# Twelve silu gates moved from the merge steps into the prompt's attention

## The chip, the cores and the metric

The kernel runs on one core of one Trainium2 chip. The metric is the device time of one execution in microseconds. Engine names are those of the profile: PE is TensorE (PEld its weight loads), DVE is VectorE, ACT is ScalarE, POOL is GpSimd, SP is SyncE.

## The reference, cut to what matters

One layer is computed for a prompt of 512 tokens and for eight sample tokens, each of the eight with its own cached past. Three branches (nsa, fox, mem) each give 512 features; each is multiplied by silu of its own projection of the normalised input, projected to 1024 features, weighted by a sigmoid gate and summed.

```python
br = jnp.stack([o_nsa * jax.nn.silu(nsilu), o_fox * jax.nn.silu(fsilu), o_mem * jax.nn.silu(msilu)], axis=2)
z = jnp.einsum('btkw,kwd->btkd', br, w_branch)
g = jax.nn.sigmoid(bgate.reshape(B, T, N_BRANCH, D_MODEL))
merged = jnp.sum(g * z, axis=2)
return _rmsnorm(jnp.einsum('btd,de->bte', merged, w_out), g_post)
```

## The kernel before, in words

The stages follow one another: caches are compressed, inputs projected, then `prompt(k)` does the prompt's attention, then `sample_and_merge(k)` does the eight sample tokens and, between their steps, the prompt's merge. Each engine has its own program, written out by hand in order, and waits on semaphores.

`prompt` works on 56 units: 16 of fox, 32 of nsa (slc and win), 8 of mem. A set of fox or nsa is four units with t = 0 to 3, a unit being a 128-row block of queries for two heads against (t+1)·128 keys. In its turn for unit u, PE does `scores(u+2)` (line L1231 and, for the mask, L1239), then `values` of a set that has just ended (L1263 or L1270, into one of two `o_bank`s), then `turn(u)`, the transposes (L1250). DVE does `maximum(u+2)` (L1288), `normalise(u+1)`, `place(u)` (copies its half of the transposed block, L1305) and, for odd groups, `result_out` into `k.oT` (L1310). ACT does `exponential(u+2)` (L1332), `place(u)` for the other half (L1339) and `result_out` for even groups. `turn(u)` waits for both halves of `place(u-1)`. SP only sends outputs (`outs`) here.

`sample_and_merge` has eight steps b = 0 to 7. In a step PE spreads queries (L1596), does `small_values(b-1)` (L1645, L1648), `turn_sums(b-2)` (L1658, L1660), the page values of token b-1 (L1610), and the three statistics products of the softmax (L1619, L1622, L1625). DVE copies the sums (L1959), scores pages (L1895, L1897) and the small caches (L1881, L1885), takes maxima (L1925, the last of four being the one over 264 columns) and goes on to the softmax. POOL gathers the selected rows `d_slc` in 16 indirect DMAs (L1561), which wait for `small_values(b-1)`, because there is one buffer. The first step has no page values.

Between these pieces, in nine slots of a step, stands the merge. Its items: for each of 36 projections (12 silu, 24 sigmoid) two halves of 260 columns (L1577, eight weight blocks each, so 16 PE instructions), and for each of the 24 sigmoid ones also a branch product (L1585). `Plan.FIRST` and `Plan.LATER` say how many items each slot takes: 19 in step 0 and 11 in each later one, 96 in all. A silu item is evicted by ACT (L1784, L1786, L1787) and multiplied into `k.oT` by DVE (L1830); a sigmoid one is merged by DVE in L1839 and L1842.

Of the kernel before, what the change touches and what calls it, by code (L numbers as in the profile page):

```python
# [1148 lines left out]
def prompt(k):  # L1149
# [38 lines left out]
    with ExitStack() as cx:  # L1188
# [21 lines left out]
        def result(u):  # L1210
            name, c = GROUPS[u.group]
            return k.oT[:, PLACE[name] + c, :]
# [4 lines left out]
        with nc.Block() as block:  # L1217
            @block.sync
            def _(sp):
                for dst, src in outs:  # L1220
                    sp.dma_start(dst, src).then_inc(out_done, 16)
                sp.wait_ge(out_done, 16 * len(outs))

            @block.tensor
            def _(te):
# [27 lines left out]
                def values(u):  # L1253
# [31 lines left out]
            def _(ve):  # L1285
# [29 lines left out]
                for u in units:  # L1315
                    if u.no + 2 < U:
                        maximum(units[u.no + 2])
                    if u.no + 1 < U:
                        normalise(units[u.no + 1])
                    place(u)  # L1320
                    if u.no and ends_group(units[u.no - 1]):
                        result_out(units[u.no - 1])
                result_out(units[-1])

            @block.scalar
            def _(sc):
# [14 lines left out]
                def result_out(u):  # L1341
                    if u.group % 2 == 0:
                        sc.wait_ge(o_done, u.set_no + 1)
                        nc.scalar.activation(result(u), o_bank[0][:, :], ACT.Copy).then_inc(o_out[0], 1)
# [3 lines left out]
                for u in units:  # L1348
                    if u.no + 2 < U:
                        exponential(units[u.no + 2])  # L1350
                    place(u)
                    if u.no and ends_group(units[u.no - 1]):
                        result_out(units[u.no - 1])
                result_out(units[-1])
# [6 lines left out]
class Plan:  # L1361


    FIRST = (2, 3, 2, 2, 2, 3, 2, 2, 1)
    LATER = (1, 2, 1, 1, 1, 2, 1, 1, 1)
    SILU, GATE = 12, 3 * DC
    ITEMS = 2 * SILU + 3 * GATE
# [7 lines left out]
    @classmethod  # L1375
    def part(cls, item):

        if item < 2 * cls.SILU:
            return item // 2, item % 2
        return cls.SILU + (item - 2 * cls.SILU) // 3, (item - 2 * cls.SILU) % 3  # L1380
# [7 lines left out]
    @classmethod  # L1388
    def products(cls, items):

        return items // 2 if items <= 2 * cls.SILU else cls.SILU + (items - 2 * cls.SILU) // 3


def sample_and_merge(k):
# [9 lines left out]
    SILU, GATE = Plan.SILU, Plan.GATE  # L1404
    LASTB = NB - 1
    with ExitStack() as cx:
# [26 lines left out]
        silu_s, gate_s = sb("e_silu_s", [P, SILU, NB]), sb("e_gate_s", [P, GATE, NB])  # L1433
# [58 lines left out]
        with nc.Block() as block:  # L1492
# [74 lines left out]
            def _(te):  # L1567
                def merge_item(item):
# [11 lines left out]
                    else:  # L1580
                        n = product - SILU
                        te.wait_ge(wb_in[n % 2], 16 * (n // 2 + 1))
                        te.wait_ge(e_free, product if n else 4)
# [177 lines left out]
            def _(sc):  # L1761
                def load_gate(product):

                    if product < SILU:
                        at = (C_NSILU, C_FSILU, C_MSILU)[product // 4] + (product % 4) * P
                    else:
                        d, b = (product - SILU) // 3, (product - SILU) % 3
                        at = C_BGATE + b * D + d * P
# [6 lines left out]
                def merge_item(item):  # L1775
# [4 lines left out]
                    func, own = (ACT.Silu, silu_s[:, product, :]) if product < SILU else (ACT.Sigmoid, gate_s[:, product - SILU, :])  # L1780
# [4 lines left out]
                    else:  # L1785
                        nc.scalar.activation(own, gate_bank[n % 2][:, T - TH:TH], func)  # L1786
                        nc.scalar.activation(e[product % 2][:, TH:T], gate_bank[n % 2][:, 0:T - TH], func).then_inc(g_out, 1)  # L1787
                        if product + WR < SILU + GATE:
                            load_gate(product + WR)
                        if product >= SILU and product - SILU + 1 < GATE:  # L1790
                            after(sc, z_done, product - SILU)
                            load_branch(product - SILU + 1)
# [28 lines left out]
            def _(ve):  # L1821
# [5 lines left out]
                def merge_product(product):  # L1827
                    ve.wait_ge(g_out, 2 * product + 2)
                    if product < SILU:
                        nc.vector.tensor_tensor(k.oT[:, product, :], e[product % 2], k.oT[:, product, :], ALU.mult).then_inc(e_free, 1)  # L1830
                        return
                    n = product - SILU
# [217 lines left out]
                for b, own in enumerate((sn[:, 0], k.of[:, :, :], k.om[:, :, :])):  # L2050
                    nc.vector.tensor_tensor(br_s[:, 4 * b:4 * b + 4, :], silu_s[:, 4 * b:4 * b + 4, :], own, ALU.mult).then_inc(br_s_done, 1)
# [22 lines left out]
def hybrid_step(nc, x_prompt, x_sample, cache_nsa_cmp, cache_nsa_slc, state_nsa_win, cache_fox_kv, cache_fox_logf,  # L2074
# [56 lines left out]
    with ExitStack() as cx:  # L2131
# [28 lines left out]
        k.of, k.om = sb("of", [P, 4, NB]), sb("om", [P, MH, NB])  # L2160
        k.sfe = sb("sfe", [P, EARLY, PAGES, H])
# [51 lines left out]
```

## Time and profile before

| what | value |
|---|---|
| times of three runs | 1462.05, 1466.52, 1468.99 us |
| median | 1466.52 us |
| span of the profiled execution | 1455.1 us |
| instructions | 27566 |
| PE busy | 1237.1 us (85%) |
| DVE busy | 801.4 us (55%) |
| ACT busy | 247.7 us (17%) |
| POOL busy | 171.8 us (12%) |

The profiled execution has a span, from its first instruction to its last; its own device time is not listed beside it. The median of the three timed runs lies 11.4 us above that span. Matmuls are pipelined, so PE's busy share says little by itself; its waits say more. PEclk is the share of TensorE's clock that was granted: 1.00 is 2.4 GHz and 0.50 is 1.2 GHz.

### The profile page before, as it was taken

Reading aid. Unit: us, or ns where it says so; the run is one execution under the profiler, and the core shown is the slowest. Engines: PE = TensorE matmul, PEld = TensorE weight load, DVE = VectorE, ACT = ScalarE, POOL = GpSimd, SP = SyncE. Lnnn points to the kernel's source line nnn. Section 1 sums busy time; section 2 is a strip of 40 time slices with the busy share of each in tenths; the row PEclk is TensorE's granted clock in tenths of the full one; section 3 lists DMA queues with packets and bytes.
Section 4 is the critical chain, followed back from the end, with each engine's and each line's share of the span. In section 5 each row is a group of like instructions: output and inputs, shape, how many; then the busy total and the mean of one; then the engine's idle time right before and its main releaser. Section 6 shows DMA issues by size and latency. Waiting matters only on the chain. (4 is left out here: it accounts for less than half of the span.)

```text
span 1455.1 us, 27566 instructions
## 1 busy us (share of the span) xinstructions
PE 1237.1 (85%) x10063; PEld 854.5 (59%) x10063; DVE 801.4 (55%) x1186; ACT 247.7 (17%) x694; POOL 171.8 (12%) x153
## 2 busy tenths in 40 slices
PE   0888987999998588998888997989796979797995
PEld 0788876886887464555546864546353645454331
DVE  1335340398999942456664366485757586725023
ACT  0011151112111201335441121010101010100113
POOL 0000000110000000000004051405050505040000
PEclk9999998999999765999899998989998999998898
DMA  8897604377888715000009369698978688776840
GB/s 225 247 300 238 228 13 145 95 239 237 276 273 292 199 23 232 15 1 1 0 1 315 97 185 309 212 303 261 314 228 286 221 296 276 233 224 209 282 191 30
DMA packets 206021, 282.08 MB, mean 194 GB/s; under 512 B 21933, under 2 KB 126918, under 8 KB 205438
## 3 DMA queue, kind: packets, MB, share of 16 engines
q1 hardware_dynamic: 110078, 202.47, 41.6%
q10 hardware_dynamic: 89376, 60.01, 14.3%
q0 software_dynamic: 6432, 17.83, 3.8%
q8 instruction: 80, 1.31, 0.4%
q14 instruction: 55, 0.45, 0.1%
HBM read 273.32 MB, written 11.11 MB: 195 GB/s over the span
## 5 line engine op out<-in xcount | busy, mean ns | idle before, releaser
L1577 PE MATMUL bank<-xnT,e_wg 128*128 128x260 f32 x1152 | 276.5, 398 | 0.9 <-DMA e_wg<-in_w_in 0.9
L1577 PEld LDWEIGHTS bank<-xnT,e_wg 128*128 128x128 f32 x1152 | 224.5, 198 | 77.9 <-issue 30.7
L581 PE MATMUL score_banks<-xnT,oT 128*128 128x260 f32 (+1 forms) x864 | 198.0, 387 | 9.3 <-DMA oT<-in_w_in 9.3
L1561 POOL DMA_INDIRECT d_slc<-in_cache_nsa_slc,selrow x128 | 152.4, 1191 | 387.9 <-PE score_banks L1648 343.9
L581 PEld LDWEIGHTS score_banks<-xnT,oT 128*128 128x128 f32 (+1 forms) x864 | 162.1, 190 | 39.6 <-DMA oT<-in_w_in 9.6
L257 PE MATMUL score_banks<-c_cols,c_w 64*64 64x64 f32 (+1 forms) x4096 | 130.6, 223 | 56.4 <-DVE c_cols L296 39.9
L257 PEld LDWEIGHTS score_banks<-c_cols,c_w 64*64 64x64 f32 x4096 | 127.0, 139 | 60.2 <-issue 59.9
L1585 PE MATMUL bank<-oT,e_wb 128*128 128x512 f32 x192 | 101.3, 677 | 21.6 <-DVE cst L1839 12.3
L296 DVE COPY c_cols<-oT 128x1024 f32<-128x1024 f32 x48 | 49.1, 1149 | 100.2 <-DMA oT<-in_cache_nsa_cmp 100.2
L1610 PE MATMUL bank<-d_vpage,d_pf 128*8 128x512 f32 x512 | 81.3, 648 | 17.7 <-DMA d_vpage<-in_cache_fox_kv 17.7
L1585 PEld LDWEIGHTS bank<-oT,e_wb 128*128 128x128 f32 x192 | 40.3, 218 | 82.5 <-issue 82.3
L1288 DVE TENSOR_REDUCE f_nm<-score_banks 128x2 f32<-128x512 f32 (+3 forms) x56 | 45.0, 803 | 73.8 <-PE score_banks L1239 72.9
L1784 ACT ACTIVATE cst<-bank 128x260 f32<-128x260 f32 x36 | 14.0, 388 | 308.9 <-PE bank L1577 308.9
L1895 DVE TENSOR_TENSOR d_kpage<-d_kpage,d_qrow 128x2048 f32<-128x2048 f32 x24 | 54.8, 2284 | 3.8 <-DMA d_kpage<-in_cache_fox_kv 3.7
L1885 DVE TENSOR_REDUCE d_ss<-d_kpage 128x16 f32<-128x1024 f32 (+1 forms) x32 | 56.1, 1754 | 1.1
L1897 DVE TENSOR_REDUCE sfe<-d_kpage 128x32 f32<-128x2048 f32 x24 | 54.9, 2286 | 0.8
L1332 ACT ACTIVATE mnT<-score_banks,f_nm 128x256 f32<-128x256 f32 (+3 forms) x76 | 38.8, 516 | 77.9 <-DVE f_nm L1288 77.9
L741 DVE TENSOR_TENSOR mt<-mt,p_qrow 128x1024 f32<-128x1024 f32 x40 | 48.9, 1223 | 2.7 <-DMA mt<-in_cache_fox_kv 2.7
L743 DVE TENSOR_REDUCE sfe<-mt 128x16 f32<-128x1024 f32 x40 | 48.8, 1220 | 1.4
L743 DVE TENSOR_REDUCE sfe<-oT 128x16 f32<-128x1024 f32 x40 | 48.8, 1220 | 1.4
L1231 PE MATMUL score_banks<-fm 64*128 64x128 f32 (+3 forms) x192 | 45.1, 551 | 5.2 <-PEq L2107 5.2
L741 DVE TENSOR_TENSOR oT<-oT,p_qrow 128x1024 f32<-128x1024 f32 x40 | 49.0, 1225 | 0.6 <-DMA oT<-in_cache_fox_kv 0.6
(368 smaller groups left out, 1422.0 us busy)
## 6 DMA issues: line engine op xcount, KB each, us to landing
d_vpage<-in_cache_fox_kv SPq DMA_DIRECT2D x256, 256.0 KB, 4.5
d_kpage<-in_cache_fox_kv SPq DMA_DIRECT2D x96, 256.0 KB, 5.6
oT<-in_cache_fox_kv SPq DMA_DIRECT2D x80, 256.0 KB, 3.9
mt<-in_cache_fox_kv SPq DMA_DIRECT2D x80, 256.0 KB, 3.7
e_wg<-in_w_in ACTq DMA_DIRECT2D x36, 512.0 KB, 6.3
oT<-in_cache_nsa_cmp SPq DMA_DIRECT2D x128, 128.0 KB, 3.7
oT<-in_w_in ACTq DMA_DIRECT2D x13, 1024.0 KB, 8.6
oT<-in_cache_nsa_cmp ACTq DMA_DIRECT2D x64, 128.0 KB, 3.6
```

The costliest lines, as they stand in the source:

```text
L257: last = nc.tensor.matmul(hp[s][half][rows, v, 0:n], w1[rows, v, d, :], cols[s][rows, v, d, 0:n], start=d == 0, stop=d == HD - 1)
L296: nc.vector.tensor_copy(dst, src).then_inc(page_free[slot], 1)
L581: last = nc.tensor.matmul(pj[ch.n % 2][i][0:ch.w, 0:NM if ch.mem else TH], w[:, c, ch.off:ch.off + ch.w], rhs, start=c == 0, stop=c == DC - 1)
L741: nc.vector.tensor_tensor(slot, slot, qrow[b % 2][:, :].unsqueeze(1).to_broadcast([P, KR, BRW]), ALU.mult).then_inc(k_times, 1)
L743: nc.vector.tensor_reduce(k.sfe[:, b, g * KR:(g + 1) * KR, :], slot.rearrange("p n (h d) -> p n h d", h=H), AX, ALU.add).then_inc(k_free, 1)
L1561: nc.gpsimd.indirect_dma_start(out=slc[:, n, :], out_offset=None, in_=k.cache_slc, in_offset=bass.IndirectOffsetOnAxis(ap=k.selrow[:, at:a ...
L1577: last = nc.tensor.matmul(gate_bank[n % 2][:, 0:TH], wg[product % WR][:, c, :], k.xnT[:, c, part * TH:(part + 1) * TH], start=c == 0, stop ...
L1585: last = nc.tensor.matmul(z_bank[:, :], wb[n % 2][:, c, :], k.oT[:, (n % 3) * 4 + c, :], start=c == 0, stop=c == 3)
L1610: last = nc.tensor.matmul(fv_bank[part:part + H, :], pf[:, page, :], vpage[:, (n % VG) * KR + i, :], start=g == 0, stop=g == GROUPS - 1)
L1885: nc.vector.tensor_reduce(ss[:, first:first + tiles, g * R:(g + 1) * R].rearrange("p n r -> p r n"), product, AX, ALU.add).then_inc(small_ ...
L1895: nc.vector.tensor_tensor(pages, pages, qrow[:, 0, :].unsqueeze(1).to_broadcast([P, KR, BRW]), ALU.mult).then_inc(k_times, 1)
L1897: nc.vector.tensor_reduce(k.sfe[:, b % EARLY, g * KR:(g + 1) * KR, :], pages.rearrange("p n (h d) -> p n h d", h=H), AX, ALU.add).then_inc ...
```

## The change

The twelve silu projections leave the merge and go into `prompt`. Their 24 halves run on PE as `gate_half(n)`, one in the turn of each odd unit u = 1, 3, ..., 47, after `scores(u+2)` and `values`, ahead of `turn(u)`. The weights are loaded by SP into parts of `k.oT` and `k.fm` that are not in use. ACT takes tanh of half the projection, and DVE forms (tanh + 1)·projection in `k.oT`; the factor 0.5 is applied where the attention's result is multiplied in. So all twelve `result_out` are now on DVE, each with a product in place of a copy, and there is one result bank, the other being the gates'. The merge has 72 items: 11 in step 0, nine in each of steps 1 to 6, seven in step 7.

```diff
-        o_out = [sem(f"f_o_out{i}") for i in range(2)]
+        o_out = sem("f_o_out")
-        pt_bank, o_bank = ps[4:6], ps[6:8]
+        pt_bank, o_bank, gate_bank = ps[4:6], ps[6], ps[7][:, 0:TH]
+        halves_due = lambda u: (u.no // 2,) if u.no % 2 and u.no // 2 < 2 * len(GROUPS) else ()
...
+                for group in range(2):
+                    load_gate(group)
                 for dst, src in outs:
                     sp.dma_start(dst, src).then_inc(out_done, 16)
+                for group in range(2, len(GROUPS)):
+                    sp.wait_ge(gate_done, 2 * (group - 1))
+                    if group == 8:
+                        sp.wait_ge(s_done, 4 * 4)
+                    load_gate(group)
...
-                    bank, done = o_bank[u.group % 2], ends_group(u)
-                    if u.group >= 2 and u.kind != "win":
-                        te.wait_ge(o_out[u.group % 2], u.group // 2)
+                    bank, done = o_bank, ends_group(u)
+                    if u.group and u.kind != "win":
+                        te.wait_ge(o_out, u.group)
...
+                def gate_half(n):
+                    group, part = n // 2, n % 2
+                    if part == 0:
+                        te.wait_ge(w_in[group % 2], 16 * (group // 2 + 1))
+                    after(te, gate_out, n)
+                    for c in range(DC):
+                        last = nc.tensor.matmul(gate_bank, weights(group)[:, c, :], k.xnT[:, c, part * TH:(part + 1) * TH],
+                                                start=c == 0, stop=c == DC - 1)
+                    last.then_inc(gate_done, 1)
...
+                    for n in halves_due(u):
+                        gate_half(n)
                     turn(u)
...
+                def gate_product(n):
+                    group, part = n // 2, n % 2
+                    w = (T - TH) if part else TH
+                    ve.wait_ge(gate_tanh, n + 1)
+                    if part:
+                        nc.vector.scalar_tensor_tensor(out=k.silu_s[:, own(group), :], in0=k.silu_s[:, own(group), :], scalar=1.0,
+                                                       in1=gate_bank[:, w:TH], op0=ALU.add, op1=ALU.mult)
+                    half = k.oT[:, own(group), part * TH:part * TH + w]
+                    nc.vector.scalar_tensor_tensor(out=half, in0=half, scalar=1.0, in1=gate_bank[:, 0:w], op0=ALU.add, op1=ALU.mult).then_inc(gate_out, 1)
...
-                    if u.group % 2:
-                        ve.wait_ge(o_done, u.set_no + 1)
-                        nc.vector.tensor_copy(result(u), o_bank[1][:, :]).then_inc(o_out[1], 1)
+                    ve.wait_ge(o_done, u.set_no + 1)
+                    ve.wait_ge(gate_out, 2 * u.group + 2)
+                    nc.vector.scalar_tensor_tensor(out=result(u), in0=result(u), scalar=0.5, in1=o_bank[:, :], op0=ALU.mult, op1=ALU.mult).then_inc(o_out, 1)
...
+                    for n in halves_due(u):
+                        gate_product(n)
...
+                    sc.wait_ge(gate_done, n + 1)
+                    if part:
+                        nc.scalar.activation(k.silu_s[:, own(group), :], gate_bank[:, w:TH], ACT.Tanh, scale=0.5)
+                    nc.scalar.activation(k.oT[:, own(group), part * TH:part * TH + w], gate_bank[:, 0:w], ACT.Tanh, scale=0.5).then_inc(gate_tanh, 1)
...
                         exponential(units[u.no + 2])
+                    for n in halves_due(u):
+                        gate(n)
                     place(u)
...
-    FIRST = (2, 3, 2, 2, 2, 3, 2, 2, 1)
-    LATER = (1, 2, 1, 1, 1, 2, 1, 1, 1)
-    SILU, GATE = 12, 3 * DC
-    ITEMS = 2 * SILU + 3 * GATE
+    FIRST = (1, 2, 1, 1, 1, 2, 1, 1, 1)
+    LATER = (1, 1, 1, 1, 1, 1, 1, 1, 1)
+    GATE = 3 * DC
+    ITEMS = 3 * GATE
```

In the sample's part, the stored gates `silu_s` of the eight tokens now carry the factor 0.5 where they are used, in one instruction as before.

## Rows read from the trace of the kernel before

**Rows 1.** Busy time by stretch: window, length, then engines, PEclk, DMA share, GB/s.

```profile
552.00:579.00 27.00, 26.66 (x77) 15.39 (x78) 7.74 (x20) 6.26 (x23) 0.00 (x0) 0.50 0.75 291
579.00:743.00 164.00, 146.64 (x823) 88.79 (x824) 97.79 (x264) 70.90 (x233) 0.00 (x0) 0.94 0.02 8
...
766.00:850.00 84.00, 81.22 (x404) 66.57 (x405) 32.97 (x53) 12.91 (x36) 16.89 (x17) 0.96 0.63 191
850.00:1278.00 428.00, 373.72 (x1846) 219.02 (x1845) 284.64 (x355) 40.38 (x100) 118.67 (x96) 0.91 0.81 265
```

**Rows 2.** Chain that ended last, in order of time: start, us, what.

```profile
779.09 15.39 DMA e_wg<-in_w_in
794.53 35.33 PE bank L1577 x160
```

**Rows 3.** Waits of PE, 579 to 743: us in total, times, longest.

```profile
PE bank L1250 <- ACT mt L1339: 8.3, 5, 1.8
PE bank L1250 <- ACT f_pt L1339: 6.5, 4, 1.6
PE bank L1250 <- DVE f_pt L1305: 1.0, 1, 1.0
PE bank L1250 <- DVE mt L1305: 1.0, 1, 1.0
```

**Rows 4.** Busy time by stretch, within the attention, as in group 1.

```profile
613.00:616.40 3.40, 3.40 (x16) 2.63 (x15) 1.84 (x5) 1.58 (x5) 0.00 (x0) 0.50 0.00 0
...
722.20:725.60 3.40, 3.40 (x14) 2.42 (x15) 1.43 (x4) 1.15 (x5) 0.00 (x0) 0.50 0.00 0
```

**Rows 5.** Instructions by line and form: busy, mean ns of one, idle before.

```profile
L1784 ACT ACTIVATE cst<-bank 128x260 f32<-128x260 f32 x36 | 14.0, 388 | 308.9 <-PE bank L1577 308.9
...
L1784 ACT ACT_TABLE_LOAD x7 | 9.0, 1283 | 8.4 <-issue 8.3
```

**Rows 6.** The same for the results and products of DVE.

```profile
L1830 DVE TENSOR_TENSOR oT<-cst,oT 128x512 f32<-128x512 f32 x12 | 8.3, 691 | 45.7 <-ACT cst L1787 45.7
L1310 DVE COPY oT<-bank 128x512 f32<-128x512 f32 x6 | 4.1, 682 | 2.3 <-PE bank L1263 2.3
```

**Rows 7.** Timeline of DVE in step 0: start, us, instruction.

```profile
797.45 2.28 DVE L1881 TENSOR_TENSOR d_kpage<-d_slc,d_ybuf 128x2048 f32<-128x2048 f32 x1
...
825.18 0.62 DVE L1925 TENSOR_REDUCE d_mx<-cst 128x8 f32<-128x264 f32 x1
```

**Rows 8.** Waits of DVE, 850 to 1345: us in total, times, longest.

```profile
DVE d_ybuf L1959 <- PE score_banks L1660: 52.9, 6, 9.2
...
DVE d_kpage L1881 <- DMA d_slc<-in_cache_nsa_slc,selrow: 15.5, 2, 12.1
```

**Rows 9.** Waits of PE, 766 to 1345.

```profile
PE score_banks L1619 <- DVE d_mx L1925: 21.2, 6, 6.9
```

**Rows 10.** Timeline from step 0's end to step 3's start, in order of time.

```profile
849.49 1.10 PE L1596 MATMUL score_banks<-cst 128*128 128x512 f32 x2
...
898.61 0.61 DVE L1925 TENSOR_REDUCE d_mx<-cst 128x8 f32<-128x264 f32 x1
...
922.99 1.49 PE L1596 MATMUL score_banks<-cst 128*128 128x512 f32 x2
...
945.61 1.85 POOL L1561 DMA_INDIRECT d_slc<-in_cache_nsa_slc,selrow  x1 [0.30 <-issue]
...
957.05 2.28 DVE L1881 TENSOR_TENSOR d_kpage<-d_slc,d_ybuf 128x2048 f32<-128x2048 f32 x1
...
972.54 0.61 DVE L1925 TENSOR_REDUCE d_mx<-cst 128x8 f32<-128x264 f32 x1
...
991.35 1.58 PE L1596 MATMUL score_banks<-cst 128*128 128x512 f32 x2
```

**Rows 11.** Timeline of PE at the last step's end.

```profile
1327.76 3.77 PE L1577 MATMUL bank<-xnT,e_wg 128*128 128x260 f32 x16
...
1332.77 3.70 PE L1585 MATMUL bank<-oT,e_wb 128*128 128x512 f32 x8
```

More of the change, by code:

```diff
@@ L1210, in result @@
         def result(u):
-            name, c = GROUPS[u.group]
-            return k.oT[:, PLACE[name] + c, :]
+            return k.oT[:, own(u.group), :]
         def in_bank(u, j):
@@ L1219, in _, with load_gate @@
             def _(sp):
+                def load_gate(group):
+                    product = own(group)
+                    at = (C_NSILU, C_FSILU, C_MSILU)[product // 4] + (product % 4) * P
+                    sp.dma_start(weights(group), k.w_in[:, at:at + P].rearrange("(c p) n -> p c n", p=P)).then_inc(w_in[group % 2], 16)
+                for group in range(2):
+                    load_gate(group)
                 for dst, src in outs:
                     sp.dma_start(dst, src).then_inc(out_done, 16)
+                for group in range(2, len(GROUPS)):
[3 more added lines that the diff above has]
+                    load_gate(group)
                 sp.wait_ge(out_done, 16 * len(outs))
@@ L1339, in place, with gate @@
                     nc.scalar.activation(transposed(u, 1), in_bank(u, 1), ACT.Copy).then_inc(pt_right, 1)
[L1341 to L1344, printed above, removed]
+                def gate(n):
+                    group, part = n // 2, n % 2
+                    w = (T - TH) if part else TH
+                    sc.wait_ge(gate_done, n + 1)
+                    if part:
+                        nc.scalar.activation(k.silu_s[:, own(group), :], gate_bank[:, w:TH], ACT.Tanh, scale=0.5)
+                    nc.scalar.activation(k.oT[:, own(group), part * TH:part * TH + w], gate_bank[:, 0:w], ACT.Tanh, scale=0.5).then_inc(gate_tanh, 1)
                 for u in units[:2]:
@@ L1376, in part @@
     def part(cls, item):
-        if item < 2 * cls.SILU:
-            return item // 2, item % 2
-        return cls.SILU + (item - 2 * cls.SILU) // 3, (item - 2 * cls.SILU) % 3
+        return item // 3, item % 3
     @classmethod
@@ L1389, in products @@
     def products(cls, items):
-        return items // 2 if items <= 2 * cls.SILU else cls.SILU + (items - 2 * cls.SILU) // 3
+        return items // 3
 def sample_and_merge(k):
@@ L1403, in sample_and_merge @@
     WR = 3
-    SILU, GATE = Plan.SILU, Plan.GATE
+    GATE = Plan.GATE
     LASTB = NB - 1
@@ L1580, in merge_item @@
                     else:
-                        n = product - SILU
+                        n = product
                         te.wait_ge(wb_in[n % 2], 16 * (n // 2 + 1))
-                        te.wait_ge(e_free, product if n else 4)
+                        after(te, e_free, n)
                         for c in range(4):
@@ L1779, in merge_item @@
                     n = 2 * product + part
-                    func, own = (ACT.Silu, silu_s[:, product, :]) if product < SILU else (ACT.Sigmoid, gate_s[:, product - SILU, :])
+                    func, own = ACT.Sigmoid, gate_s[:, product, :]
                     sc.wait_ge(g_done, n + 1)
@@ L1787, in merge_item @@
                         nc.scalar.activation(e[product % 2][:, TH:T], gate_bank[n % 2][:, 0:T - TH], func).then_inc(g_out, 1)
[L1788 removed]
+                        if product + WR < GATE:
                             load_gate(product + WR)
[L1790 to L1792 removed]
+                        if product + 1 < GATE:
+                            after(sc, z_done, product)
+                            load_branch(product + 1)
                 def merge_until(b, slot):
@@ L1828, in merge_product @@
                     ve.wait_ge(g_out, 2 * product + 2)
[L1829 to L1832, printed above, removed]
+                    n = product
                     d, b = n // 3, n % 3
```

21 lines of the change are left out of this document (11 added, 10 removed).

## The prediction

> **What bounds the kernel now.** I read the busy time by stretch first, to find the two stages that the change touches, then the waits of PE in each, and last the order of single instructions at the places where work leaves or arrives. The attention runs from 552 to 764, the merge steps from 766 to about 1345 [rows 1]. In the attention PE is busy 146.64 of 164 us, DVE 97.79 and ACT 70.90, and DMA does almost nothing after the outputs have gone (0.02 of the engines' time, 8 GB/s): PE sets the pace [rows 1]. The reader should look at what is missing from 164: PE waits 11 times, about once for every set of units, and always in a transpose (L1250) for a copy by ACT or DVE, 8.3 + 6.5 + 1.0 + 1.0 = 16.8 us in all [rows 3].
>
> The steps are another matter. PE is busy 373.72 of 428 us there, and DVE 284.64 [rows 1], but they take turns: DVE stands for sums that PE makes behind two merge items (52.9 us in six steps, 8.8 each) [rows 8], and later PE stands at the softmax for DVE's maxima (21.2 us in six steps) [rows 9]. So a merge item costs time in the first part of a step and nothing in the part that DVE sets. Only step 0 is filled by PE: five projections take 35.33 us in an unbroken run [rows 2].
>
> **What is added to the attention.** A half is 16 PE instructions; 160 of them take 35.33 us, so one half takes 3.53 us at the full clock [rows 2], and 24 take 84.8 us.
>
> Of this, waits come off. A gate in an odd unit stands right before `turn(u)`. The 11 waits are those of t = 1 units, whose number is odd, and a gate of 3.53 us is longer than the longest wait of 1.8 [rows 3]: while it runs, ACT and DVE finish the copy for which PE stood. I take all 16.8 off; the other bound is nothing, if the wait reappears behind the gate, but ACT and DVE are busy for 43% and 60% of the stretch [rows 1] and only gain time on PE.
>
> The clock also counts. In six stretches of 3.40 us, the first at 613.00 and the last at 722.20, it was at 0.50, the 1.2 GHz level [rows 4]; each costs 1.7 us of PE's work, 10.2 together, and each begins within 4 us of one of the waits. With the waits gone they should go; the bounds are 0 and 10.2, and I take 7. The stretch from 552 to 579 at 0.50 stays as long as it is, since PE is busy for 26.66 of its 27 us already [rows 1].
>
> The Trainium skill (TensorE: Matmul & The Clock Gate, "The HAM clock gate") says that the slow level is the default and that activity lifts it. By that rule the whole 10.2 would come off, 3.2 more than I take; the trace agrees in that low stretches follow waits, but five of the 11 waits have none behind them.
>
> ACT and DVE get more, but beside PE. ACT adds 12 evictions of 260 columns at 388 ns, and as many of 252 and 8, some 11 us [rows 5]; it loses six copies. DVE adds 24 products over about 260 columns, half of a 512-column product of 691 ns each, some 9 us with the short ones, and takes over six results at about 0.69 us, 4 us [rows 6]. That makes 111 of 164 us for DVE and about 80 for ACT, against a PE that needs some 60 more than 164. I cost them at nothing. Were that cover gone, both would be 24 us. The result's product replaces a copy of 682 ns by one of about 691 ns: nothing.
>
> Waits that are new: PE's wait for weights has behind it `turn(u)` and all later units. The first two loads are issued at 552 ahead of the outputs, the next ones two projections, eight units, before their use, with the DMA engines idle; in the merge one late load stood 15.39 us in the chain [rows 2], which is what one miss would cost here. On SP only later gate loads and the last wait for outputs stand behind the new waits. One result bank makes PE wait for DVE's product of the group before; there are at least two units between, and the product takes 0.7 us: nothing. The loads cost the merge's queue nothing; they leave it.
>
> Attention: 84.8 - 16.8 - 7 = **+61**, bounds 57.8 and 84.8, and 68 if only the clock fails.
>
> **What the steps give back.** 24 items leave: eight from step 0, two from each of steps 1 to 6, four from step 7.
>
> Step 0. DVE could start on the gathered rows at 797.45, and its last maximum ended at 825.80 [rows 7]; between, it stood for silu halves. In step 2 the same work, with a page scored (two operations of 2.28) and one merge product, took from 957.05 to 973.15, 16.1 us [rows 10]. Without the page and with one more 0.7-us product that is 12.2: the maxima would end at 809.7, 16.1 earlier. PE has nine items to do until then, 31.8 us from about 770, and keeps up. From the last maximum to the end of `small_values` (the next L1596) step 0 took 23.7, step 1 23.8 and step 2 18.2 us [rows 7, 10]. Step 2 has there the order that every step now gets: two halves, then a branch product in slot 0. I take 20, so 829.7 for 849.5: 20 back, bounds 16 and 21.6.
>
> Slot 1, before DVE's wait of 8.8 us [rows 8], keeps one item of two: 3.53 back per step. But the gather starts from the same point, and in two steps (1 and 7) DVE stands for it, 15.5 us [rows 8]: nothing there. In step 2 the last gather was issued at 945.61, 11.4 us before its rows were used without a wait [rows 10], so 3.53 fits. Five steps: 17.6. The bounds are 0, if the gather lands just in time, and 24.7 for all seven.
>
> Slot 5 also keeps one of two. It lies where DVE runs on and PE stands afterwards [rows 9]: nothing back. If PE were late in every step, it would be 7 x 3.53 = 24.7.
>
> The softmax stretch of steps 1 to 6 lay between 18.2 and 23.8 [rows 10], 21 in the middle. With the order of the short one, and one low stretch of the clock (1.7) because PE stands longer before it, it is 19.9: 6 x 1.1 = 6.6 back, bounds 0 and 16.8.
>
> Step 7 now ends its items in slot 6. The half of 3.77 us before the second statistics product leaves the path; of the branch product of 3.70 behind it only what DVE's softmax doesn't cover [rows 11]. I take 6, bounds 3.7 and 7.4.
>
> Sum: 20 + 17.6 + 6.6 + 6 = **-50.2**. Net +10.8 on a span of 1455.1, or 1465.9; with the 11.4 us by which the median lies above that span, 1477.
>
> **The rivals.**
>
> *The steps return everything (faster).* Slots 1 and 5 both stand on the path: 50.2 + 24.7 = 74.9, net -13.9, 1452.6. For it: PE is busy 87% of these steps [rows 1]. Against: 21.2 us of waits on DVE's maxima [rows 9], which more PE time would not cause. It decides from a return of 68 us on. Chance 0.13.
>
> *An even exchange.* The clock's low stretches all go (57.8), and step 0, the softmax stretches and step 7 return their upper bounds: 21.6 + 17.6 + 16.8 + 7.4 = 63.4. Net -5.6, 1461; what lies between this and the forecast within 7.3 us of no change belongs here. For it: steps with the new order exist and took 18.2 [rows 10]. Against: PE's longer waits. Chance 0.27.
>
> *The gather becomes the wait of every step.* Slot 1 returns nothing: net +28.4, 1495. For it: it is already so in two of seven steps [rows 8]. Against: the 11.4 us [rows 10]. Chance 0.07.
>
> *The clock falls in the steps.* PE does three items and `small_values` in the softmax stretch, 18.2 us at the full clock; were half of that at 1.2 GHz, each of six stretches would be some 9 us longer, less the 1.7 counted: +44, net +55, 1521. Against: it was 0.91 over the steps [rows 1]. Chance 0.03.
>
> *ACT changes tables around each tanh.* 24 times two loads of 1.28 us [rows 5], 62 us, on an engine that the units' copies wait for; with half of it on the path, net +42, 1508. The Trainium skill (ScalarE: Activation LUTs, "Table sets: the hidden batching unit") puts tanh in exp's set, by which it would be 0; no run here has shown it. Chance 0.02.
>
> **How the numbers follow.** The forecast, +10.8, has 0.48; its own range is 1470 to 1486. About 0.5%, 7.3 us, is what a measurement of this kernel can tell from no change. Slower: 0.48 + 0.07 + 0.03 + 0.02 = 0.60; same 0.27; faster 0.13. The range runs from the even exchange to the gather's case, 1460 to 1496, and leaves out the tables, the clock and most of the full return.
>
> **What would show it.** Right: the attention's end moves from 764 to about 825; L1250's waits before 743 fall to under 3 us, the low stretches there to one or two; the maxima of step 0 end some 44 us after the stage's start, not 60; DVE's wait at the sums falls from 8.8 to about 5.3 a step, and PE's wait for the maxima grows from 21.2 to over 40. Wrong: waits of PE for gate weights, table loads beside tanh, a wait of DVE for the gathered rows in more than two steps, or a wait for the maxima that doesn't grow, which would mean that slot 5's items were on the path.

## The result and the profile after

The changed kernel took 1474.18 us (median of 18 runs, 1462.36 to 1481.87), the kernel before, measured beside it, 1467.4 us (18 runs, 1453.29 to 1473.61). The medians lie 6.8 us apart; the measured ratio is 1.0063, 95% interval 1.0042 to 1.0084: 6 to 12 us slower. The forecast was 10.8 us slower, 1477.

Read the two stages first. Busy time by stretch of the changed kernel, columns as in [rows 1]; the attention runs from 563.1 to 826.5, the steps follow.

```profile
563.00:579.00 16.00, 15.87 (x44) 8.78 (x45) 3.51 (x10) 3.23 (x13) 0.00 (x0) 0.52 0.97 342
579.00:803.00 224.00, 224.00 (x1240) 156.44 (x1240) 115.41 (x314) 83.58 (x275) 0.00 (x0) 1.00 0.14 45
...
826.50:910.90 84.40, 73.86 (x301) 47.92 (x302) 45.52 (x62) 8.74 (x21) 30.63 (x28) 0.86 0.66 207
910.90:1361.00 450.10, 362.88 (x1845) 200.99 (x1843) 293.55 (x385) 37.63 (x91) 126.13 (x102) 0.87 0.79 262
```

From 579 to 803 PE is busy for 224.00 of 224 us at a clock of 1.00: no wait and no low stretch is left where there were eleven and six [rows 3, 4]. The low level is seen only at the attention's start, to 578.2, so 15 us and not the 26.5 of [rows 1]. In the steps the clock is lower than before, 0.86 and 0.87 for 0.96 and 0.91.

What was added, as instructions by line: operation and tiles, count, shortest/median/longest in ns, first and last start. The 24 halves of 16 matmuls stand on two lines, by where their weights lie.

```profile
L1297 PE MATMUL bank<-xnT,oT x256: 382/382/385, 580.8 to 728.7; 128*128 128x260 f32 x128
...
L1297 PE MATMUL bank<-xnT,fm x128: 382/382/385, 735.6 to 798.9; 128*128 128x260 f32 x128
...
L1388 ACT ACTIVATE oT<-bank x24: 374/382/388, 584.5 to 799.4; 128x260 f32<-128x260 f32 x12, 128x252 f32<-128x252 f32 x12
```

The attention took 263.4 us for 213.9, and everything behind it 645.1 for 688.9: +49.5 and -43.8. The stages ahead of it, which the change does not touch, took 563.1 for 552.3 in these two executions; a second profile of the kernel before (below) has 560.7 there. So two single profiles differ by 10.8 us before the change begins, as much as the whole effect, and only the two later stages are compared here. That the attention ends at 826.5, where about 825 was forecast, is luck: it began 10.8 us later and grew by 11.5 less.

The steps, waits of PE and then of DVE from 826 to 1363: us in total, times, longest. They answer to [rows 8, 9].

```profile
PE bank L1651 <- DMA d_vpage<-in_cache_fox_kv: 43.2, 11, 6.3
PE score_banks L1660 <- DVE d_mx L1960: 29.4, 7, 5.6
PE bank L1626 <- DVE cst L1874: 11.8, 2, 11.1
PE bank L1626 <- DMA e_wb<-in_w_branch: 7.6, 1, 7.6
```

```profile
DVE d_ybuf L1994 <- PE score_banks L1701: 30.0, 6, 5.8
DVE d_kpage L1916 <- DMA d_slc<-in_cache_nsa_slc,selrow: 25.1, 5, 19.9
...
DVE d_kpage L1930 <- DMA d_kpage<-in_cache_fox_kv: 12.0, 5, 7.3
```

DVE's wait for the sums fell from 8.8 to 5.0 us a step, but it now stands for the gathered rows five times where it had stood twice, 25.1 us for 15.5 (19.9 of it in step 7, 12.1 before). More than two such waits was one of the prediction's signs of being wrong. PE's wait for the maxima grew from 21.2 to 29.4, not to 40; more of its idle time stands in front of V pages.

Step 0 in the timeline of DVE (scores on the gathered rows, last maximum; [rows 7]) and in the chain:

```profile
854.00 2.29 DVE L1916 TENSOR_TENSOR d_kpage<-d_slc,d_ybuf 128x2048 f32<-128x2048 f32 x1
...
869.12 0.62 DVE L1960 TENSOR_REDUCE d_mx<-cst 128x8 f32<-128x264 f32 x1
```

```profile
843.12 17.52 DMA e_wb<-in_w_branch
860.68 5.79 PE bank L1626 x8
```

The maxima end at 869.74, 43.2 us after the stage's start (44 was forecast, 59.6 was before). A branch weight of 17.5 us has taken the place of the unbroken run of projections in the chain [rows 2].

To read the steps one by one, each is cut at three points of the trace: the end of `small_values` of the step before, the start of DVE's first product on gathered rows, the end of the last maximum, the end of its own `small_values`. The table has means over steps 1 to 6 in us, worked out from these starts and ends, with the landing of the step's last gather packet, and steps 0 and 7 whole. The rows below the first three are experiments.

| kernel | to the gathered rows' scores | gather landed | on to the last maximum | softmax stretch | step 0 | step 7 |
|---|---|---|---|---|---|---|
| before | 34.1 | 29.7 | 16.7 | 20.5 | 83.4 | 67.0 |
| before, second profile | 33.5 | 30.4 | 16.7 | 20.5 | 83.4 | 67.0 |
| changed | 31.4 | 30.3 | 16.8 | 20.1 | 67.1 | 58.3 |
| before, item to slot 5 | 31.6 | 31.0 | 17.2 | 22.2 | 83.5 | 74.5 |
| changed, item 5 to 1 | 33.0 | 30.1 | 15.4 | 19.6 | 65.3 | 58.5 |
| changed, item 2 to 1 | 31.2 | 30.5 | 16.8 | 19.6 | 66.1 | 59.0 |
| changed, half gather | 28.4 | 15.9 | 16.8 | 20.3 | 67.0 | 44.8 |
| before, half gather | 33.0 | 13.6 | 16.7 | 19.6 | 84.2 | 55.7 |
| product in the shadow | 31.1 | 30.0 | 15.4 | 18.9 | 65.9 | 57.1 |

### The profile page after: what moved, and what is told of

It is laid out like the page before. It is cut to its first block and busy times, and to the rows that moved or that the text cites. A ratio compares the mean times of both kernels' runs of the same rounds, so it can differ in the third digit from the quotient of the medians.

```text
span 1471.6 us, 27592 instructions
## 1 busy us (share of the span) xinstructions
PE 1230.7 (84%) x10063; PEld 846.5 (58%) x10063; DVE 809.2 (55%) x1216; ACT 245.0 (17%) x687; POOL 177.7 (12%) x153
## 5 line engine op out<-in xcount | busy, mean ns | idle before, releaser
L1618 PE MATMUL bank<-xnT,e_wg 128*128 128x260 f32 x768 | 197.7, 415 | 1.4 <-DMA e_wg<-in_w_in 1.4
L1602 POOL DMA_INDIRECT d_slc<-in_cache_nsa_slc,selrow x128 | 156.6, 1223 | 349.9 <-PE score_banks L1689 304.7
L1618 PEld LDWEIGHTS bank<-xnT,e_wg 128*128 128x128 f32 x768 | 155.9, 207 | 65.8 <-issue 26.5
L257 PEld LDWEIGHTS score_banks<-c_cols,c_w 64*64 64x64 f32 x4096 | 126.7, 139 | 65.6 <-issue 65.5
L1651 PE MATMUL bank<-d_vpage,d_pf 128*8 128x512 f32 x512 | 86.4, 686 | 45.4 <-DMA d_vpage<-in_cache_fox_kv 45.3
L296 DVE COPY c_cols<-oT 128x1024 f32<-128x1024 f32 x48 | 50.2, 1163 | 101.3 <-DMA oT<-in_cache_nsa_cmp 83.8
L1822 ACT ACTIVATE cst<-bank 128x260 f32<-128x260 f32 x24 | 9.3, 387 | 352.6 <-PE bank L1618 352.6
L1930 DVE TENSOR_TENSOR d_kpage<-d_kpage,d_qrow 128x2048 f32<-128x2048 f32 x24 | 54.9, 2286 | 12.1 <-DMA d_kpage<-in_cache_fox_kv 12.0
L1297 PE MATMUL bank<-xnT,oT 128*128 128x260 f32 x256 | 58.8, 383 | 0.0
L1651 PEld LDWEIGHTS bank<-d_vpage,d_pf 128*8 128x8 f32 x512 | 8.8, 89 | 82.8 <-DMA d_vpage<-in_cache_fox_kv 56.0
L1297 PEld LDWEIGHTS bank<-xnT,oT 128*128 128x128 f32 x256 | 47.4, 190 | 6.5
L1916 DVE TENSOR_TENSOR d_kpage<-d_slc,d_ybuf 128x2048 f32<-128x2048 f32 x16 | 36.6, 2287 | 25.1 <-DMA d_slc<-in_cache_nsa_slc,selrow 25.1
```

What stands on the lines that cost most here:

```text
L257: last = nc.tensor.matmul(hp[s][half][rows, v, 0:n], w1[rows, v, d, :], cols[s][rows, v, d, 0:n], start=d == 0, stop=d == HD - 1)
L296: nc.vector.tensor_copy(dst, src).then_inc(page_free[slot], 1)
L1297: last = nc.tensor.matmul(gate_bank, weights(group)[:, c, :], k.xnT[:, c, part * TH:(part + 1) * TH], start=c == 0, stop=c == DC - 1)
L1602: nc.gpsimd.indirect_dma_start(out=slc[:, n, :], out_offset=None, in_=k.cache_slc, in_offset=bass.IndirectOffsetOnAxis(ap=k.selrow[:, at:a ...
L1618: last = nc.tensor.matmul(gate_bank[n % 2][:, 0:TH], wg[product % WR][:, c, :], k.xnT[:, c, part * TH:(part + 1) * TH], start=c == 0, stop ...
L1651: last = nc.tensor.matmul(fv_bank[part:part + H, :], pf[:, page, :], vpage[:, (n % VG) * KR + i, :], start=g == 0, stop=g == GROUPS - 1)
```

## The experiments

**The kernel before, profiled again.** No edit.

> The kernel before once more, for its trace: the profile of the changed kernel shows the attention starting 10.8 us later than the profile of before, in stages that the change doesn't touch, and the clock rising 15 us after the attention's start where it took 26.5 before. If these are variations from execution to execution, this trace differs from the first one of the same kernel in the same places by several us, while attention and merge steps at equal clock stay within 2 us. If they belong to the kernels, this trace repeats the first within 1 us.

It took 1466.43 us (span 1464.6). Attention 219.4 and the rest 684.5, where the first profile has 213.9 and 688.9; the steps agree within about 1 us each, except that steps 5 and 6 were 1.3 and 1.6 shorter. Against this profile the change is +44.0 and -39.4. The low stretches of the attention did not agree, so starts and lengths vary between executions of one kernel. Here, as in the other runs, the time is 1.8 us above the span of the profile; so the first profile of the kernel before, with a span of 1455.1, belongs to an execution of some 1457 us, faster than the three that were timed. Whole attentions by stretch, of the kernel before, of its second profile, and of the changed kernel, one fence each:

```profile
552.30:766.20 213.90, 189.59 (x968) 114.05 (x968) 118.02 (x318) 85.97 (x286) 0.00 (x0) 0.89 0.11 43
```

```profile
560.70:780.10 219.40, 196.49 (x968) 119.30 (x968) 118.06 (x318) 86.30 (x286) 0.00 (x0) 0.86 0.11 42
```

```profile
563.10:826.50 263.40, 256.18 (x1352) 175.09 (x1352) 132.60 (x360) 94.66 (x316) 0.00 (x0) 0.97 0.18 59
```

With two levels, 0.5 and 1, length times clock (taken before it is rounded to two digits) is what the stage would take at the full clock: 190.4 and 188.0 before, 255.9 after. What the clock cost is the rest, half of the time at the low level: 23.5 and 31.4 before, 7.5 after. Behind its start the first profile has six low stretches of 3.4 us, the second three of 10.2 and five of 3.4.

**One eighth of each projection.** In the changed kernel `gate_half` does one of its chunks, so seven eighths of the silu projection are left out.

```
-                    for c in range(DC):
+                    for c in range(1):
...
-                                                 start=c == 0, stop=c == DC - 1)
+                                                 start=True, stop=True)
```

> The changed kernel with one of eight weight blocks in each gate half, so that seven eighths of the silu projections are left out; ACT, DVE, loads and waits are unchanged. Theory: the attention is longer by PE's time for the gates alone. A half then takes 0.44 us in place of 3.53, 74 us less of PE's work, of which some 17 us of waits and 10 of the clock come back: the attention lasts 215 to 225 us (263.4 in the changed kernel, 213.9 before), and the time is 0.972 to 0.980 of before, the return of the steps alone. Rival, that waits on ACT, DVE, the weights or the single result bank lengthen it: the attention stays over 235 us, and the time over 0.985.

1419.16 us, ratio to the kernel before 0.9693 (0.9656 to 0.973), a little beyond the range. The attention went from 263.4 to 220.7 us and the rest stayed (642.8). At the full clock it is 199.6, 9 to 12 us above the two profiles of the kernel before, and the 24 eighths take 10.6. ACT's and DVE's gate work, the loads and the one bank were all still there, at no cost: PE's time alone is what the gates cost the attention, less the waits that a whole half covers. Those were back here, 13.3 us for ACT's copies.

**One item moved between slots 1 and 5, in each kernel.** `LATER` is the number of items in each slot of a later step.

```
-    LATER = (1, 2, 1, 1, 1, 2, 1, 1, 1)     (before)
+    LATER = (1, 1, 1, 1, 1, 3, 1, 1, 1)
...
-    LATER = (1, 1, 1, 1, 1, 1, 1, 1, 1)     (changed)
+    LATER = (1, 2, 1, 1, 1, 0, 1, 1, 1)
```

> The kernel before, with one merge item of each later step moved from slot 1 to slot 5 (slot 1 has one item, slot 5 three); the work is the same. Theory: an item costs time only in slot 1, where DVE waits for the sums behind it, and is free in slot 5, where PE waits afterwards. DVE's wait at the sums falls from 8.8 to about 5.3 us a step, PE's wait for the maxima from 21.2 us to under 10, and the time falls by 8 to 16 us, to about 0.992 of before; less if PE now comes late to the softmax. Rival, that the steps are set by the sum of PE's work: the slot doesn't matter, and the time stays within 3 us of before.

> The changed kernel, with the item of slot 5 of each later step put into slot 1, which has two again; the work is the same. Theory: the return of slot 1 (14 us) is lost again, +10 to +17 us over the changed kernel, some 1.015 of before, and DVE's wait at the sums is back at 8.8 us a step. Rival, that the return of the steps came from fewer items wherever they stand: the time stays within 3 us of the changed kernel, 1.006 of before.

Both theories missed; the time of the second run is that of its rival. The kernel before with the item in slot 5: ratio 1.0049 (1.0021 to 1.0077). Its first stretch fell by 2 us and stopped where the gather lands (31.6, landed 31.0), but the softmax stretch grew by 1.7 and step 7 by 7.5. That does not price a third item in slot 5, because the counts also shift the order of the items. PE now stood 58.3 us for DVE's merges ahead of branch products, where it had stood 21.7, and came to the softmax 2.0 to 3.6 us behind the maxima in steps 2 to 6. Waits of PE in this run:

```profile
PE bank L1585 <- DVE cst L1839: 29.2, 3, 12.4
PE bank L1585 <- DVE mt L1839: 29.1, 3, 12.6
```

The changed kernel with the item in slot 1: 1471.33 us, ratio 1.005 (1.0029 to 1.0071), within the changed kernel's own interval. Its first stretch did grow by 1.6, but the next one shrank by 1.4. The order shifted here too: the branch product went from slot 3 to slot 2, and its merge on DVE (1.4 us) left the stretch behind the gathered rows. The run mixed two edits, so two more take them apart.

**The item from slot 2 to slot 1,** with the branch products where they were.

```
+    LATER = (1, 2, 0, 1, 1, 1, 1, 1, 1)
```

> The changed kernel with one merge item of each later step moved from slot 2 (behind the selected rows' scores) to slot 1 (between the last page scores and the selected rows' scores); the branch products stay at slots 0, 3 and 6, where the earlier shift of an item to slot 1 had moved one of them too. If the seventeen microseconds forecast for slot 1 are real, an item of 3.53 us there delays the selected rows' scores by 2 to 3.5 us in five or six steps, as far as the gather (landed 30 to 31 us after the step's start in the changed kernel) does not hide it: 10 to 14 us slower than the changed kernel, about 1.014 of the kernel before. The rival, that the gather's landing alone sets when the selected rows' scores start: no change, 1.006 of the kernel before.

Ratio 1.0065 (1.0032 to 1.0097): the rival, no change. DVE's wait for the sums grew from 30.0 to 46.0 us, 2.7 in each of six steps, and the scores on the gathered rows began when they had begun (31.2 for 31.4). Slot 1 has room for an item in the changed kernel. The room comes about equally from DVE's waits for gathered rows (25.1 to 17.1) and for K pages (12.0 to 3.4): what lands by DMA sets when these scores begin.

```profile
DVE d_ybuf L1994 <- PE score_banks L1701: 46.0, 6, 9.0
...
DVE d_kpage L1916 <- DMA d_slc<-in_cache_nsa_slc,selrow: 17.1, 2, 16.0
...
DVE d_kpage L1930 <- DMA d_kpage<-in_cache_fox_kv: 3.4, 1, 3.4
```

**The branch product into the gather's shadow.**

```
+    LATER = (1, 1, 2, 1, 1, 0, 1, 1, 1)
```

> The changed kernel with the middle branch product of each later step at slot 2 in place of slot 3, and the item of slot 5 at slot 2 as well. Where the gather limits the step, VectorE waits for the selected rows anyway; its merge of 1.4 us then lies in that wait and not between the selected rows' scores and the maxima. Expected from the run with the item at slot 1, where that stretch fell from 16.7 to 15.4 us: 1.3 us in each of seven steps, 7 to 9 us faster than the changed kernel, about 1.000 of the kernel before. If the merge is no term of that stretch: 1.006, as the changed kernel.

1454.2 us, ratio 0.9947 (0.9925 to 0.9969): faster than expected, and than both kernels. In the timeline of DVE the merge (L1874, L1877) stands ahead of the first product on gathered rows (L1916 on d_slc):

```profile
1038.97 0.68 DVE L1874 TENSOR_TENSOR cst<-cst,bank 128x512 f32<-128x512 f32 x1
1039.68 0.69 DVE L1877 TENSOR_TENSOR mt<-mt,cst 128x512 f32<-128x512 f32 x1
...
1047.30 2.29 DVE L1916 TENSOR_TENSOR d_kpage<-d_slc,d_ybuf 128x2048 f32<-128x2048 f32 x1
```

The stretch to the maxima lost the 1.4 us. Slot 5 is empty in this run too, but it is also empty in the two mixtures below, where a merge stands in this stretch and it lasts 16.7; so the merge is the 1.4. The softmax stretch lost 1.7 in four of six steps, which I had not counted. The timeline of PE has it: first the changed kernel behind a step's maxima, then this one.

```profile
1079.29 0.39 PE L1660 MATMUL score_banks<-cst,d_mx 128*28 128x128 f32 x1 [5.13 <-DVE d_mx L1960]
1079.61 1.90 PE L1651 MATMUL bank<-d_vpage,d_pf 128*8 128x512 f32 x8
1081.43 4.71 PE L1618 MATMUL bank<-xnT,e_wg 128*128 128x260 f32 x16
```

```profile
1062.74 0.28 PE L1660 MATMUL score_banks<-cst,d_mx 128*28 128x128 f32 x1 [2.92 <-DVE d_mx L1960]
1062.96 1.04 PE L1651 MATMUL bank<-d_vpage,d_pf 128*8 128x512 f32 x8
1063.93 3.77 PE L1618 MATMUL bank<-xnT,e_wg 128*128 128x260 f32 x16
```

The same page of V took 1.90 and 1.04 us, the same half 4.71 and 3.77: 1.8 us of PE at the low level. PE stood 5.1 us for the maxima in the one and 2.9 in the other, so in this step DVE's 1.4 us are paid a second time as clock. The length of the stand alone does not tell it: in step 1 of this run PE stood 2.9 us as well, and 3.4 us at the low level follow.

**Half of the gather, in each kernel.** After step 0 only eight of 16 gathers are issued; half of the selected rows are left out.

```
-                    for n in range(NSLC):
+                    for n in range(NSLC if b == 0 else NSLC // 2):
...
-                        ve.wait_ge(slc_in, (b + 1) * 16 * NSLC)
+                        ve.wait_ge(slc_in, (b + 2) * 8 * NSLC)
```

> The changed kernel with eight of the sixteen gathers in each step after the first; the other eight tiles of selected rows keep what the first step put there, so half of the selected rows are left out. If the gather's landing (29.6 to 33.4 us after the step's start) limits the steps of the changed kernel, the wait for selected rows (25 us in five) goes, and a step falls back on the last page scores and the item of slot 1: 3 to 5 us less in each of seven steps, 20 to 35 us in all, 0.983 to 0.992 of the kernel before. If the forecast of the slots was right that TensorE's items set the step, there is little change: 1.002 to 1.006.

> The kernel before with eight of the sixteen gathers in each step after the first, so that half of the selected rows are left out, as in the changed kernel's run without them. If merge items set the start of the selected rows' scores in the kernel before (33 to 36 us after the step's start, gather landed at 28 to 32), nothing changes in steps 2 to 6, step 1 gains up to 3 us and the last step 10 to 15 us, where no page scores remain: 0.988 to 0.992 of the kernel before. If the gather limited the kernel before as well: 2 to 5 us more in each of five steps, 0.975 to 0.985.

Changed kernel: 1447.07 us, ratio 0.9898 (0.9857 to 0.9938), as expected. The wait for gathered rows is gone (25.1 to 0.2 us), that for K pages falls from 12.0 to 5.2, and the first stretch falls to 28.4: that is where PE and the pages would let DVE begin. It is 3.0 below the changed kernel with the whole gather, and 4.6 below the kernel before with the same half (33.0). Step 7, which has no page left to score, falls by 13.5.

Kernel before: the stretches answer to the expectation and the time does not. Steps 2, 3, 5 and 6 begin their gathered scores as in its second profile, within 0.1 us; step 4 gains 1.9, step 1 0.7, and step 7 falls by 11.3. From the attention's end on it took 668.0 us for the second profile's 684.5; 16.5 us less of the whole time is 0.989. The timed ratio is 0.9828 (0.9789 to 0.9867), in the range of the rival, from four runs of which the profiled one was the slowest (1454.53 us, median 1442.18). That execution spent 784.8 us ahead of the steps, where the two profiles of the kernel before have 766.2 and 780.1. No trace of a faster one is kept, so about 8 us stay open.

**Six gates in the attention, six in the steps.** Twelve halves, one at each unit where PE stood for a copy [rows 3]; ten items in a later step, 16 in the first.

```
+        GATED, FIRST_GATED = 6, 4
+        halves_due = lambda u: (u.no // 4,) if u.no % 4 == 1 and u.no // 4 < 2 * GATED else ()
...
+    FIRST = (2, 2, 2, 2, 2, 2, 2, 1, 1)
+    LATER = (1, 1, 2, 1, 1, 1, 1, 1, 1)
```

> Only six of the twelve silu gates (of heads with their attention groups four to nine) are projected in the prompt's attention, one half in every fourth unit, at the units where TensorE waited for maxima in the kernel before; the other six stay merge items. Merge steps: 16 items in the first, ten in each later one. Attention: 189 us at full clock before, plus 12 halves of 3.53 us, less the same 18 us of waits: 213 at full clock, some 6 us over the kernel before when the low-clock stretches are taken off. The steps return some 20 us (one of the two slots that lost items, the shortened first step). Expected 0.984 to 0.995 of the kernel before. If an item less in a step returns nothing: 1.004.

1444.22 us, ratio 0.9887 (0.9847 to 0.9927). This is in the range. The attention took 226.2 us at 0.97, or 218.7 at the full clock, 6 more than expected. PE's waits for the copies in the transposes fell from 16.8 to 3.0 us with half as many gates as the change has; that is 13.8 less and not 18, which is 4 of the 6.

```profile
PE bank L1268 <- DVE mt L1335: 2.1, 5, 0.9
PE bank L1268 <- DVE f_pt L1335: 0.9, 4, 0.2
```

**Two mixtures that failed.** Six gates with nine items in a later step (21 in the first), and nine gates with nine (15 in the first), both with `LATER` of the shadow run. For nine gates the halves stand at three of every eight units:

```
+        halves_due = lambda u: (u.no // 8 * 3 + u.no % 8 // 3,) if u.no % 8 in (1, 4, 7) and u.no < 48 else ()
```

> As the kernel with six gates in the attention, but with nine merge items in each later step, placed as in the run with the middle branch product in the gather's shadow, and 21 items in the first step in place of 16. The later steps fall from 67.2 us (470.2 us in seven) to the 64.2 of that run (449.2 us in seven): 21 us back, less the last step's two further items, which lie in its wait for the selected rows. The first step grows by five items of 2.1 to 3.5 us: 10 to 18 us. Net 3 to 11 us faster than the six gates with ten items: 0.981 to 0.987 of the kernel before. The rival, that the first step hides none of its items and the later ones gain only the merge in the shadow: 0.992.

> Nine of the twelve gates in the attention (18 halves, three in every eight units), three left as merge items; nine items in each later step with the middle branch product in the gather's shadow, 15 in the first. Attention: 189 at full clock plus 18 halves of 3.53 us less 18 of waits, 234.5, about 242 with the first low-clock stretch, 21 less than with all twelve. The first step grows by three items of 2.1 to 3.5 us against the kernel with all twelve. Net 10 to 15 us faster than the branch product in the shadow alone: 0.984 to 0.988 of the kernel before. If each gate cost the steps what it gives the attention: 0.995.

1489.63 us, ratio 1.015 (1.0111 to 1.019), and 1500.2 us, 1.0233 (1.0201 to 1.0264). I had copied the counts and not the order. In the shadow run step 1 begins with the third item of a gate, the branch product; here it begins with the first, so branch products fall on slots 2, 4 and 8. A step of the first mixture in the timeline of DVE: a merge between the gathered rows' scores and the maxima, and another one inside the softmax (the maxima, L1975, end at 1077.2).

```profile
1069.52 0.68 DVE L1889 TENSOR_TENSOR cst<-cst,bank 128x512 f32<-128x512 f32 x1
...
1084.16 0.34 DVE L1984 TENSOR_TENSOR d_ss<-d_ss,score_banks 128x72 f32<-128x72 f32 x2 [5.95 <-PE score_banks L1672]
...
1088.82 0.69 DVE L1889 TENSOR_TENSOR cst<-cst,bank 128x512 f32<-128x512 f32 x1 [0.87 <-issue]
```

The softmax stretch was 24.2 and 24.0 us in the two kernels, for 18.9 in the shadow run, and steps 1 to 6, with the same nine items each, took 433.7 and 432.7 us in sum, for 392.1. Five more items in step 0 cost 4.2 us each (95.5 for 74.4 with six gates and ten items): it is filled by PE, 90.24 of 95 us busy. The second kernel's attention took 263.3 us with 18 halves, as long as with 24. At the full clock that is 245.7 for 255.9, where six halves fewer should give 21 us; one wait of PE says why:

```profile
PE bank L1268 <- ACT mt L1385: 8.3, 5, 1.8
```

Sets of four units use the tiles f_pt and mt in turn, and the halves stand at the first, fourth and seventh of eight units (counted from 0): the second unit of an f_pt set has one, that of an mt set has none. The five waits on mt are those of [rows 3], to the tenth; the four of ACT's copies on f_pt are gone. The clock was 0.93, which cost 17.7 us for 7.5 in the changed kernel: the attention began with 25 us at the low level, and 10.2 more followed.

**The second branch weight loaded early,** on top of the shadow run.

```
-                        if product + 1 < GATE:
+                        if 0 < product < GATE - 1:
...
                 load_branch(0)
+                load_branch(1)
```

> The changed kernel with the middle branch product in the gather's shadow, and with the second branch weight loaded at the head of ScalarE's work in the merge steps and not behind the second half of the first gate. In the changed kernel TensorE waited 7.6 us for a branch weight in the first step and the chain shows that load with 17.5 us. Expected: 3 to 5 us less in the softmax stretch of the first step (23.3 to some 19 or 20 us): 0.991 to 0.993 of the kernel before. If another transfer or VectorE sets that stretch: no change, 0.995.

1449.06 us, ratio 0.9894 (0.9859 to 0.9929). A little below the range. Step 0 fell from 65.9 to 60.5 us, 2.4 of it in the softmax stretch (23.3 to 20.9) and 2.4 ahead of it, on the way from the gathered rows' scores to the maxima (14.6 to 12.2), which was not expected. PE's wait for the weight fell from 8.0 us and is not gone:

```profile
PE bank L1626 <- DMA e_wb<-in_w_branch: 3.3, 1, 3.3
```

## Why the prediction came out, point by point

**The attention, +61 forecast, +49.5 measured.** The first two terms held. 84.8 of halves less 16.8 of waits is 68.0; at the full clock the attention grew by 65.5 (255.9 for 190.4), and by 67.9 against the second profile's 188.0. A half took 3.51 us from its first matmul to PE's next instruction, where 3.53 was assumed, the eighth of it shows that PE alone pays, and the kernels with six and nine gates show that the waits go only where a half stands before the transpose of a t = 1 unit. The nothings (ACT, DVE, bank, loads, tables) were nothing: PE waits for none of them from 579 to 803, and ACT loads no table in the attention.

The mis-sized term is the clock. "I take 7" of 10.2 became 16.0 in this pair of profiles and 23.9 against the second profile of before. All the dips went; by the rule of the Trainium skill (TensorE: Matmul & The Clock Gate, "The HAM clock gate") the whole 10.2 was to come off, and the trace agrees. And "the stretch from 552 to 579 at 0.50 stays as long as it is" failed: it was 15 us in the changed kernel, and in the second profile of before the first low stretch ended 15 us after the start too, with low stretches of 10.2 us soon behind it. In two other profiles of the change's attention, those of the item moved from slot 5 to 1 and of the early branch weight, it was 25 us. One profile of the kernel before could not tell that.

**The steps, -50.2 forecast, -43.8 measured.** By the pair of profiles:

- Step 0: 20, measured 16.3, within its bounds. The maxima ended as forecast (43.2 for 44), by two errors that cancel: the gathered rows' scores began 27.5 us after the stage's start, where 31.3 was taken over from before, and from there to the maxima it took 15.7 us for 12.2, because DVE stood 3.4 us for a branch product. The softmax stretch stayed at 23.9. The step it was compared with had its branch weight; here `load_branch` of the next product stood behind the gate's second half, and the chain went through it. Loading it early gave 5.4 us back, and the 12.2 was met.
- Slot 1: 17.6, measured 14.5 over seven steps, and 10.9 against the second profile. The size nearly held in the first pair, and the reason was half wrong. The "11.4 us" of room ran from the issue of the last gather, in one step; from its landing there were 3.5 us in that step, and 4.4 in the mean (34.1 and 29.7 in the table). With half of the gather in both kernels the removed items are worth 4.6 a step; with the whole of it 2.7 came through. The gather's landing kept the rest in four of the six steps, in steps 1 and 5 a K page. So the rival in which the gather becomes the wait of every step was right on who waits in most of them, and wrong on the price.
- Slot 5: nothing, which no run here prices: in the run with three items there PE's waits for DVE's merges changed with the order.
- The softmax stretch of steps 1 to 6: 6.6, measured 2.2. The forecast length of 19.9, with a low stretch of 1.7, was met (20.1). What was mis-sized is "21 in the middle", from the two steps of [rows 10]: the mean of the six was 20.5. The 1.7 itself is real (the low level cost 1.7 to 2.5 us in each of these stretches, and not the 9 of the rival in which the clock falls), and the shadow run took it away in four of six steps.
- Step 7: 6, measured 8.1 in its softmax stretch, beyond the bound of 7.4, and 2.1 more ahead of it, where nothing was forecast.
- "PE's wait for the maxima grows to over 40" failed, with 29.4. It did grow, so the sign that slot 5's items were on the path is not given: PE's idle time went ahead to the V pages, 43.2 us where the second profile of before has 14.1.

So both sums were too large, the attention's by 11.5 and the steps' by 6.4, and the errors nearly cancel; that the time came out so close is in part luck. The forecast of slower rests on a difference of two terms of 50 to 60 us, each known to about 10. What decides the sign is the order of a few items: the same change with its branch product one slot earlier is faster than the kernel before.

## What to carry to other kernels

When work moves from a stage with idle time into one that an engine fills, cost it where it goes at its full length less the waits it covers, and put it exactly at those waits: twelve halves there removed 14 of 17 us of waits, and 18 halves, not all of them there, left five waits standing. Where it leaves, ask what lands next: taking away an item pays only down to the next transfer, here a gather and K pages, which let 2.7 of 4.6 us through. When a schedule is a list of counts, check which item falls in which slot after each edit; the same counts with another first item cost some 41 us in six steps.

## What the runs showed of the hardware

TensorE's low clock level can double a short delay of VectorE. In step 3 of the changed kernel, after a stand of 5.1 us for the maxima, the next matmuls took 1.90 us for 1.04 and 4.71 for 3.77; in step 3 of the shadow run, after a stand of 2.9, they did not. The length of the stand is no rule, since step 1 of the shadow run has 3.4 us at the low level behind a stand of 2.9. Two profiles of the same kernel differed in the attention by 5.5 us, with 23.5 and 31.4 us lost to the clock, while its length at the full clock agreed within 2.4 us; such lengths are best compared after the clock has been divided out.
